# Late values among the last pair's tiles, PSUM buffers in layer 0's feed-forward, products per head

### Which function is being tuned?

```python
def a_mixer(hn, pos, caches, w_in, q_g, k_g, w_out):          # D_MODEL 1024, 8 heads of 64
    qkv = (hn @ w_in).reshape(n, T, 3, N_GROUPS, A_HEADS, HEAD_DIM)
    for g, (window, dil) in enumerate(A_GROUPS):               # (128,1), (512,4), (2048,16)
        q = rope(rms_norm(qkv[:, :, 0, g], q_g[g]), pos)
        k = rope(rms_norm(qkv[:, :, 1, g], k_g[g]), pos)
        v = qkv[:, :, 2, g]
        o, lse = dilated_attention(q, k, v, window, dil)       # softmax(q k^T / 8) v, and log of the sum
    wts = softmax(lse over the groups)
    return (sum over g of o * wts) @ w_out

def conv_ffn(hn, conv_state, w_up, conv_w, conv_b, w_down):    # D_FF 2816
    u = hn @ w_up
    uc = concatenate([conv_state, u])
    c = sum((conv_w[j] * uc[:, j:j + T] for j in range(3)), conv_b)
    gate, val = split(c, 2)
    return (silu(gate) * val) @ w_down
```

### What does the change do?

The order of the parts becomes values block 0, pairs 0 to 3, values block 1. The 17 projections of block 1, in a new order, are issued one by one among pair 3's tiles, and pair 2's value products move there too. For that, pair 3's probabilities get buffers of their own, three more places hold split weights, and pair 3's outputs get another PSUM bank. While a tile's far scores are issued, the near scores of the next tile (the other head) are issued between them. A value product, one matmul of 128x128 by 130 columns for two heads of which half was used, becomes two matmuls, each of one head's 64 columns of values by 65 columns. In layer 0's feed-forward the SiLU's output and the gate product are kept in one PSUM bank each, where each had two SBUF buffers; the norms of that part keep squares, root and scaled input in PSUM; the sample column's tap joins its state in one operation.

```diff
+LATE_VALUES = [0, 1, 2, 3, 4] + [i + r for r in range(4) for i in (5, 9, 13)]
 BLOCK_PAIRS = 2
 VW = BLOCK_PAIRS * P
 V_UNITS, PAIR_UNITS = 2 * NG, 2 * NG
-PARTS = (("v", 0), ("kq", 0), ("kq", 1), ("kq", 2), ("v", 1), ("kq", 3))
+PARTS = (("v", 0), ("kq", 0), ("kq", 1), ("kq", 2), ("kq", 3), ("v", 1))
 PART_UNITS = 6
...
 def a_slot(u):
+    if u >= U_FFN0:
+        return (0, 3, 4, 1, 2)[(u - U_FFN0) % 5]
     if u >= U_AOUT:
-        return (1, 2, 3, 4, 0)[(u - U_AOUT) % 5]
-    kind, _, i = part_of(u)
+        return (1, 5, 6, 2)[u - U_AOUT]
+    kind, blk, i = part_of(u)
     if kind == "v" and i in (2, 3):
-        return i + 1
+        return i + (3 if blk else 1)
     if u == PART_UNITS - 1:
-        return 5
+        return 7
     return len([x for x in range(u) if part_of(x)[0] == "kq" or part_of(x)[2] not in (2, 3) and x != PART_UNITS - 1]) % 3
...
+    def score_alone(p, n):
+        return [("sx",) + tile(p, n)] if n in (0, 7) else []
     def score(p, n):
-        steps = []
-        if n < 8:
-            steps.append(("sc",) + tile(p, n))
-            if not is_last(p, n):
-                steps.append(("ex",) + tile(p, n))
-        return steps
-    def score_cached(p, n):
-        return [("zc",) + tile(p, n), ("ex",) + tile(p, n)] if n < 8 and is_last(p, n) else []
+        if n >= 8:
+            return []
+        steps = [("mx",) + tile(p, n), ("sc",) + tile(p, n)]
+        steps += [("zc",) + tile(p, n)] * is_last(p, n)
+        return steps + [("ex",) + tile(p, n)]
...
+    def values_with_pair(blk, p):
+        for n, t in enumerate(LATE_VALUES):
+            order.append(("ev", "v", blk, t))
+            for g, units in enumerate(((2,), (14,), (16,))):
+                if n in units:
+                    used(v_unit(blk, g))
+                    used(v_unit(blk, g) + 1)
+            if n == 6:
+                order.append(("sev", blk))
+            if n >= 8 and (n - 8) % 3 < 2:
+                order.append(("pv", p - 1 + (n - 8) % 3, TILES[(n - 8) // 3]))
+            order.extend(turn(p, n - 2))
+            order.extend(scale(p, n - 1))
+            order.extend(score_alone(p, n))
+            if n + 2 < NVAL:
+                product_step(("v", blk), n + 2)
+            order.extend(score(p, n))
+            if n == 3:
+                order.append(("cvl", p))
+            elif n == 13:
+                order.append(("hl",))
+        order.append(("vst", blk))
+        order.extend(("pv", x, TILES[3]) for x in (p - 1, p))
+        order.extend(("os", x) for x in range(PAIRS))
...
     product_step(("v", 0), 0)
     product_step(("v", 0), 1)
@@ -425,13 +426,12 @@
     pieces_end(0)
     pair_with_next(0, ("kq", 2))
     pieces_end(1)
-    pair_with_next(1, ("v", 1))
+    pair_with_next(1, ("kq", 3))
     pieces_end(2)
-    values(1, ("kq", 3))
-    pair_with_next(2, ("end", 0))
+    pair_with_next(2, ("v", 1))
     pieces_end(3)
-    pair_alone(3)
-    order.append(("os", PAIRS - 1))
+    enable(v_unit(1, 1) + 1)
+    values_with_pair(1, 3)
     return order
...
+        E_BANK, RAW_BANK = 5, 6
+        DOWN_BANKS = (7, 4, 5, 6)
...
-            if u in (v_unit(1, 1), U_AOUT + 2):
-                act.wait_ge(k_stored[1], 16 * NG * (1 if u < U_AOUT else 2))
+            if u == v_unit(1, 1):
+                act.wait_ge(scored, 10 * 3)
+                act.wait_ge(k_stored[0], 16 * NG * 2)
+            elif u == v_unit(1, 1) + 1:
+                act.wait_ge(roped, NPIECE * PAIRS)
+            elif u == U_FFN0 + 1:
+                act.wait_ge(pv_done, 4 * PAIRS)
+                act.wait_ge(k_stored[1], 16 * NG * 2)
             act.copy(ring_hi[a_slot(u)], raw(u)).then_inc(w_hi_ready, 1)
...
+        LAST = PAIRS - 1
+        last_at = (temps[:, 0:14 * NR], temps[:, 14 * NR:28 * NR], kq_even[:, 2048:2048 + 14 * NR],
+                   kq_odd[:, KQ_END:KQ_END + 14 * NR])
+        last_small = (temps[:, 28 * NR:30 * NR], temps[:, 30 * NR:32 * NR], kq_odd[:, KQ_END + 14 * NR:KQ_END + 16 * NR],
+                      pt_more[:, 6 * NR:8 * NR])
+        pt_last = [x.rearrange("p (b h c) -> p b h c", b=7, h=2) for x in last_at]
+        pt_small_last = [x[0:12].rearrange("p (h c) -> p h c", h=2) for x in last_small]
+        pt_old_last = pt_more[:, 0:6 * NR].rearrange("p (g h c) -> p g h c", g=NG, h=2)
+        def shares(p, r):
+            return (pt_last[r], pt_small_last[r]) if p == LAST else (pt[:, r], pt_small[:, r])
...
+        def out_bank(p):
+            return SSQ if p == LAST else BO
...
+                    def score(bank, c, w, g, keys, r=r, rows=rows):
                         at = Q_AT + NQ * g + NR * r
                         return pe.matmul(ps[0:NR, bank, c:c + w], kq[p % 2][rows, at:at + NR], keys, start=True, stop=True)
+                    def near(k, i):
+                        return ((0, 260, 0, k[:, K0_AT:K0_AT + 260]), (260, 4, 1, k[:, K1_OWN + 128:K1_OWN + 132]),
+                                (264, 4, 2, region(k[:, K2_AT:K2_AT + W], "rest2")),
+                                (NEWER, P, 0, k[:, K0_AT + 260:K0_AT + 388]))[i]
                     k = kq[p % 2][rows]
                     if kind == "sx":
-                        for c, w, g, keys in ((0, 260, 0, k[:, K0_AT:K0_AT + 260]),
-                                              (260, 4, 1, k[:, K1_OWN + 128:K1_OWN + 132]),
-                                              (264, 4, 2, region(k[:, K2_AT:K2_AT + W], "rest2")),
-                                              (NEWER, P, 0, k[:, K0_AT + 260:K0_AT + 388])):
-                            mm = score(BX, c, w, g, keys)
+                        for i in range(4):
+                            mm = score(BX, *near(k, i))
                         mm.then_inc(scored_x, 1)
-                        continue
-                    if kind == "sc":
+                    elif kind == "sc":
                         if n:
                             pe.wait_ge(masked, n)
-                        for c, w, g, at in ((0, P, 1, K1_AT + P * r), (P, P, 1, K1_OWN + NEAR_AT[r // 2]),
-                                            (2 * P, 2 * P, 2, K2_AT + RUN_AT[r])):
-                            mm = score(BY, c, w, g, k[:, at:at + w])
+                        far = [(c, w, g, k[:, at:at + w]) for c, w, g, at in
+                               ((0, P, 1, K1_AT + P * r), (P, P, 1, K1_OWN + NEAR_AT[r // 2]),
+                                (2 * P, 2 * P, 2, K2_AT + RUN_AT[r]))]
+                        if no % 8 < 6:
+                            pe.wait_ge(masked_x, no + 1)
+                            r2, h2 = EXPS[no + 1][2:]
+                            rows2 = slice(HD * h2, HD * h2 + HD)
+                            def ahead(i):
+                                return score(BX, *near(kq[p % 2][rows2], i), r2, rows2)
+                            ahead(0)
+                            score(BY, *far[0])
+                            score(BY, *far[1])
+                            ahead(3)
+                            score(BY, *far[2]).then_inc(scored, 1)
+                            ahead(1)
+                            ahead(2).then_inc(scored_x, 1)
+                        else:
+                            for x in far:
+                                mm = score(BY, *x)
+                            mm.then_inc(scored, 1)
...
-                    o = ps[:, BO, 0:2 * NR]
+                        blocks += [(old_values(p)[:, g, :], old_shares(p)[:, g]) for g in range(NG)]
                     for b, (v, x) in enumerate(blocks):
-                        mm = pe.matmul(o, v, x.rearrange("p h c -> p (h c)"), start=b == 0, stop=b == len(blocks) - 1)
+                        for h in range(2):
+                            rows = slice(HD * h, HD * h + HD)
+                            mm = pe.matmul(ps[rows, out_bank(p), NR * h:NR * h + NR], v[:, rows], x[:, h], start=b == 0,
+                                           stop=b == len(blocks) - 1)
                     mm.then_inc(pv_done, 1)
...
             off = NQ - n
-            xf = columns(n_xf_buf[:, 0:KC * n], n)
+            squares = (0, 1) if no == 4 else (E_BANK, RAW_BANK)
             return Norm(no, n, lambda k: h[:, k, off:NQ],
-                        ((n_sq0[:, 0:n], n_sq1[:, 0:n]), n_sum[:, 0:n], n_rinv[:, 0:n], lambda k: xf[:, k, :]),
+                        ([ps[:, b, 0:n] for b in squares], n_sum[:, 0:n], ps[:, BX, 0:n],
+                         lambda k: ps[:, (E_BANK, RAW_BANK, 3)[k % 3], 0:n]),
                         (BX, 1), outputs, lambda eng, k: eng.wait_ge(h_added, KC * (no - 3) + k + 1), alive)
...
-                self.gate, self.val, self.e, self.raw = [[b[:, 0:self.m] for b in bufs[2 * i:2 * i + 2]] for i in range(4)]
+                self.gate, self.val, self.e = [[b[:, 0:self.m] for b in bufs[2 * i:2 * i + 2]] for i in range(3)]
+                if l == 0:
+                    self.e, self.raw = [ps[:, E_BANK, 0:self.m]] * 2, ps[:, RAW_BANK, 0:self.m]
                 self.chunks = FC * l
```

(119 more changed lines are left out.)

55 lines of the change are left out of this document (29 added, 26 removed).

### What does the profiler show before the change?

One profiled execution on the slowest core, in us unless ns is written; L12 is line 12 of the kernel. 1 busy time (PEld: TensorE's weight loads), 2 busy tenths in 40 slices (PEclk: granted clock), 3 DMA queues, 4 the chain that ended last, 5 costly groups with the idle time before them and its releaser, 6 DMA issues.

```text
span 955.5 us, 17436 instructions; the slowest of 8 cores (950.2 to 955.5 us)
## 1 busy us (share of the span) xinstructions
PE 894.4 (94%) x6837; PEld 821.0 (86%) x6837; DVE 475.7 (50%) x1195; ACT 386.5 (40%) x899; POOL 284.9 (30%) x158
## 2 busy tenths in 40 slices
PE   2899999999999999998988999898999989999999
PEld 2799988888878998886777998888999967999998
DVE  1650345444552104454336899999621567344520
ACT  3731545455455115554334433434442357233310
POOL 1511432223233104220024576767894000000000
PEclk9999999999999999998557999999999989999999
DMA  6930763213134206210027345555673980588830
GB/s 180 252 86 19 188 125 93 76 49 99 53 102 128 70 1 184 70 57 15 1 77 213 96 148 157 152 159 151 171 225 126 321 290 2 177 261 292 290 118 15
DMA packets 41051, 126.33 MB, mean 132 GB/s; under 512 B 5463, under 2 KB 13297, under 8 KB 39466
## 3 DMA queue, kind: packets, MB, share of 16 engines
q1 hardware_dynamic: 39338, 113.56, 39.1%
q10 hardware_dynamic: 1536, 11.13, 4.5%
q0 software_dynamic: 96, 0.52, 0.3%
HBM read 121.16 MB, written 15.69 MB: 143 GB/s over the span
## 4 chain that ended last, share of the span: by engine, by line
PE 71%; DVE 15%; issue 7%; ACT 4%; DMA 2%; POOL 1%; SPq 0%; DVEq 0%; ACTq 0%; POOLq 0%
PE ps L604 11%; PE ps L606 10%; PE ps L605 10%; PE ps L1506 8%; PE ps L1065 8%; PE ps L1124 4%; PE ps L1530 4%; PE ps L1028 4%; DVE arena L1564 3%; DVE arena L1559 2%; DVE arena L1562 2%; DVE arena L1566 2%; DVE arena L637 2%; PE ps L1775 2%; PE ps L1838 2%
## 5 line engine op out<-in xcount | busy, mean ns | idle before, releaser
L604 PE MATMUL ps<-xh,w_hi 128*128 128x260 f32 (+3 forms) x720 | 213.5, 296 | 9.3 <-issue 7.5
L606 PE MATMUL ps<-xh,w_lo 128*128 128x260 f32 (+3 forms) x720 | 204.5, 284 | 0.0
L605 PE MATMUL ps<-xl,w_hi 128*128 128x260 f32 (+3 forms) x720 | 204.4, 284 | 0.0
L599 POOL TENSOR_TENSOR w_lo<-w_raw,w_hi 128x1024 fp32r<-128x1024 f32 x52 | 129.2, 2493 | 245.6 <-ACT w_hi L595 245.6
L604 PEld LDWEIGHTS ps<-xh,w_hi 128*128 128x128 f32 x720 | 136.8, 190 | 15.4 <-issue 12.5
L605 PEld LDWEIGHTS ps<-xl,w_hi 128*128 128x128 f32 x720 | 137.1, 190 | 0.8
L606 PEld LDWEIGHTS ps<-xh,w_lo 128*128 128x128 f32 x720 | 136.6, 190 | 0.0
L599 POOL TENSOR_TENSOR w_more<-arena,w_more 128x1024 fp32r<-128x1024 f32 x26 | 64.3, 2485 | 28.5 <-ACT w_more L595 28.5
L1310 POOL TENSOR_TENSOR arena<-arena,rope 128x260 f32<-128x260 f32 (+2 forms) x48 | 39.1, 815 | 100.4 <-ACT arena L1163 100.0
L604 PE MATMUL ps<-xh,w_more 128*128 128x260 f32 (+1 forms) x224 | 64.4, 287 | 4.8 <-issue 4.8
L1227 DVE TENSOR_TENSOR arena<-ps,rope 128x260 f32<-128x260 f32 (+2 forms) x48 | 19.9, 414 | 95.9 <-PE ps L1028 95.8
(11 more groups left out here) (216 smaller groups left out, 1994.0 us busy)
## 6 DMA issues: line engine op xcount, KB each, us to landing
w_raw<-in_weights SPq DMA_DIRECT2D x73, 512.0 KB, 4.6
late_f<-in_weights SPq DMA_DIRECT2D x64, 512.0 KB, 5.6
arena<-in_weights SPq DMA_DIRECT2D x51, 512.0 KB, 4.6
out_cache<-in_cache ACTq DMA_DIRECT2D x23, 356.0 KB, 4.3
arena<-in_x SPq DMA_DIRECT2D x4, 512.0 KB, 9.1
out_v_a<-arena SPq DMA_DIRECT2D x2, 1024.0 KB
out_cache<-in_cache ACTq DMA_DIRECT2D x7, 292.0 KB, 4.2
arena<-in_cache SPq DMA_DIRECT2D x24, 64.0 KB, 3.2
```

The source lines that it names most:

```text
L599: eng.tensor_tensor(ring_lo[a_slot(u)], raw(u), ring_hi[a_slot(u)].bitcast(F32), ALU.subtract).then_inc(w_lo_dve if lo_on_dve(u) else w_lo ...
L604: pe.matmul(out, w[0], x[0], start=first, stop=False)
L605: pe.matmul(out, w[0], x[1], start=False, stop=False)
L606: return pe.matmul(out, w[1], x[0], start=False, stop=last)
```

### What were the times without the change?

| | |
|---|---|
| median of 3 runs | 955.03 us (954.66 to 955.62) |
| profiled execution | 957.29 us, span of its slowest core 955.5 us |
| spans of the 8 cores | 950.2 to 955.5 us |
| TensorE busy | 894.4 us, 94% |
| VectorE busy | 475.7 us, 50% |
| ScalarE, GpSimd busy | 386.5 us, 284.9 us |
| chain that ended last | TensorE 71%, VectorE 15%, issue 7%, ScalarE 4% |

### Faster or slower?

Change in run time: +2.3%.

The changed kernel takes 978.14 us (969.52 to 980.31, 4 runs) against 954.85 us before (954.06 to 955.62, 4 runs): ratio 1.0227, interval 1.0165 to 1.0289. It is slower by 23 us, and the interval leaves open whether that is more or less than 2%; 55 us faster was forecast.

What follows compares the result with a forecast made beforehand. The prediction took TensorE, slowed by gaps and clock, to bound pair 3's tiles and VectorE to bound layer 0's feed-forward. Gains of 28 + 3 + 13 + 2 + 9 = 55 us gave 900 us, range 880 to 922.

Steps and rivals of the forecast that it cites:

- 9 us counted: Value products and tile scores: half-width instructions in separate array halves overlap, an estimated gain of 9 us.
- 28 + 3 us: Pair 3's tiles: late value projections fill waits; full clock returns 28 us, less idle TensorE adds 3 us.
- 13 + 2 us: Layer 0's feed-forward: VectorE falls some 60 us, returning TensorE's idle tenth, 13 us; the norm ahead gives perhaps 2.
- The strongest way to a slower kernel: Doubled instructions cost 37 us more, waits between tiles hold the clock down; ends near 979 us; slower had chance 0.04.
- 900 us in all, chance 0.94 of faster: Whole kernel: predicted 900 us, range 880 to 922; faster 0.94, same 0.02, slower 0.04.

### Why was the prediction wrong?

**The main cause is a move that the forecast did not price.** In every step that projects a piece while a tile is worked on, the change puts the tile's far scores, its mask and its exp behind the step's projection. Moving them back ahead of it, and nothing else ("with the scores first" below), takes the changed kernel from 978 to 899.3 us. Making the same move in the kernel before takes that from 955.5 to 991.9 us. It is one closed loop: scores, 1.1 us; mask on VectorE, 0.75 us; exp on ScalarE with its sum, 1.2 us; then, in ScalarE's queue, a weight cast of 1.03 us in many steps; then the copy of the finished projection, 0.8 us, for which the projection after next waits, since it needs that PSUM bank. With the scores ahead, the projection of about 3 us runs meanwhile and hides this. With them behind, TensorE has only the value product, the transposes and the auxiliary products to do, and waits 2 us: 66.6 us of waits for ScalarE's copies on core 3. Behind about half of them matmuls start 0.22 us apart, mostly for about 3 us, not 0.12, and the granted clock averages 0.90 from 140 to 440 us where it was 1.00, which is another 29 us.

How much the move costs depends on the work beside it. Over the three stretches in which the next pair's keys and queries are projected beside the tiles, it costs core 3 about 30 us in the kernel before, 32 us in the changed kernel with whole value products (272.4 against 240.0 us) and 47 us with the split ones (278.8 against 231.4 us). The saving of the shorter product is what goes lost on top.

The Trainium skill, "PSUM — Partial Sum Buffer", section "Engine vs sequencer instructions", says that ScalarE's, VectorE's and GpSimd's queues are strictly first in, first out. The trace agrees: the copy at 192.79 us stood behind an exp that waited 5.37 us, on an engine that is 42% busy.

**Step by step:**

- *TensorE stays the bound while pairs are projected, so shorter products show in the time (9 us counted).* This step failed, and it decided the outcome: TensorE is not the bound there, it waits for ScalarE's copies. The saving in work was larger than I counted: the scores of a tile take 1.09 us for 2.18, a value product 1.30 for 2.14. None of it arrived: the three stretches with a projection beside the tiles grew from 241.4 to 278.8 us. With the scores first they take 231.4 us, 10 us less than before. The split product shows it alone: putting the whole product back changed core 3 by 0.7 us with the scores behind (963.1 to 962.4) and cost 12.9 us with the scores first.
- *The late values fill the waits among the last tiles and the clock stays up (28 + 3 us).* Half right. The values came to stand in the same loop: TensorE waited nine times, 15.8 us in all, for a copy of a value projection, and the stage gained 10.4 us. With the scores first it gained 30.4 us, and TensorE is at clock 1.00 in the 90 us that answer to the slow ones before. The size was about right, though this stage also holds half of the shorter value products and the norm: with whole products it gained 26.1 us. The order around it was not read.
- *The feed-forward returns TensorE's idle tenth, and its norm some more (13 + 2 us).* Right in kind and nearly in size: from the feed-forward's first convolution tap to the end 16.7 us are gained, alike with the scores behind and first. The gate product, 2286 ns before, takes 432 ns with its operand and its result in PSUM, and the addition of one column, 778 ns before, is gone for an operation of 270 ns that does more. TensorE is then 100% busy from 560 to 660 us, where it was 90%. VectorE's rows in that window of core 3 after:

```profile
L1682 DVE TENSOR_SCALAR arena<-ps,arena 128x1 f32<-128x1 f32 x35 | 9.4, 270 | 0.0
L1700 DVE TENSOR_TENSOR ps<-arena,ps 128x258 f32<-128x258 f32 x17 | 7.3, 432 | 0.6
```

- *The strongest way to a slower kernel: doubled instructions at the price of the old ones, and waits that hold the clock down, 979 us.* The number is right by accident. The doubled instructions cost less than the old ones, 1.30 against 2.14 us; the slower kernel came from 66.6 us of waits for copies where there had been 3 us.
- *900 us in all, chance 0.94 of faster.* With the scores first the kernel takes 899.3 us, but that agreement is in part luck too, and for an order that the change does not have. By the rows the shorter products save 16 x 0.84 + 24 x 1.09 = 40 us of work where 9 were counted, and a wait for a mask (21.7 us) and the lower clock behind it (12 us), neither of which is in the sum, take about as much back. The chance was far too high: the forecast added what each part saves, and never walked one step of the new order through ScalarE's queue, though the moved scores stood in the diff.

The remaining distance between the 963 us of an ordinary core and the 978 us of the median is a granted clock of 0.81 on two cores until about 695 us, in the feed-forward's first part. Core 7 after, 560 to 660 us:

```profile
560.00:660.00 100.00, 100.00 (x752) 100.00 (x751) 64.30 (x189) 44.85 (x64) 75.18 (x32) 0.81 0.54 162
```

It is 752 matmuls in 100 us against 830 on core 3, with TensorE never idle. Runs of other kernels of this study show it too; in one run of the kernel before, two cores span 969.0 and 968.4 us and the other six 950.7 to 953.4. Why it came in three of the four runs of the changed kernel and in none of the four with the scores first is open; no run was made for it.

### What carries over to other kernels?

Before adding up what a reordered program saves, walk one step of it through each engine's queue: for every instruction that waits, ask what stands behind it and who needs that. A chain of scores, mask and exp belongs ahead of the long product that can hide it; behind it, the copies queued after the exp come late, and TensorE waits for a ScalarE that is 42% busy. Shorter products on TensorE count only where no such loop through other engines is closed.

### What did the runs show of the hardware?

Two fp32 products on different halves of TensorE's array overlap. Split by rows (64 rows each, one head's scores in each half), 14 instructions took 1.09 us when the heads alternated, where the two groups, of 8 and of 6, had taken 1.10 and 1.08 us each with other work between them: both together took as long as either alone. When one head's came as a group behind the other's they took 1.33 us, and 1.38 us in the kernel before once the two groups stood next to each other. So adjacency gives most of it, and alternation 0.24 us. Split by columns (64 of the 128 stationary columns, 65 moving columns each), 32 instructions took 1.30 us where 16 of full width and 130 moving columns took 2.14 us; no run shows what one column half takes alone.

A product of two SBUF tensors on VectorE took 2286 ns beside GpSimd's running 2.5 us operations, and 432 ns with one of them and the result in PSUM. A sum of two SBUF tensors on VectorE (L1323), one form of 128x256, shows the same in the changed kernel, first with GpSimd idle and then beside it:

```profile
175.72 0.42 DVE L1323 TENSOR_TENSOR arena<-arena 128x256 f32<-128x256 f32 x1
...
183.53 2.41 POOL L621 TENSOR_TENSOR w_lo<-w_raw,w_hi 128x1024 fp32r<-128x1024 f32 x1 [9.42 <-ACT w_hi L617]
183.87 2.35 DVE L1323 TENSOR_TENSOR arena<-arena 128x256 f32<-128x256 f32 x1
```

The Trainium skill, "SBUF — State Buffer", section "SBUF: two separate sides", says that a VectorE operation with two SBUF inputs and a GpSimd operation that reads SBUF take one shared pair of ports in turn, each for its whole length. The durations agree with that: 0.42 us alone, and the end 0.28 us after GpSimd's beside it.

After the wait of 2.16 us that ended at 184.15 us the matmuls went from 0.12 to 0.22 us apart at 184.87 us, the lower of the two levels (1.2 GHz), and back to 0.12 us, the upper one (2.4 GHz), at about 188.3 us. It does not follow every such wait: in the same kernel a wait of 2.15 us ended at 158.82 us, and in the kernel before with its scores behind one of 1.85 us at 184.27 us, and the matmuls behind both started 0.12 us apart. Beside these two levels the granted clock stood at 0.81 on two cores for some 130 us, while the other two cores of their die stayed at 1.00.
